# A decoder layer on eight cores: another order of the input projection's weight blocks, and all convolution taps on VectorE

## The edit

The loads start with the eight G loads of two GLU column blocks; the first K load comes ninth. The Q loads stand mostly in pairs between K loads instead of alternating with G loads. The tail parts of x are loaded ahead of the first G units, and each part of the remaining tokens directly ahead of the K unit that uses it first. GpSimd computes no taps any more: VectorE's tap instructions take all four channel tiles of a half. The tables of tasks follow the new order: the first half's taps start after K unit 1, the second half's after K unit 7, and the convolution's sums stand one unit earlier on TensorE.

```diff
@@ -53,7 +53,6 @@
 GLU_COL0 = V_COL0 + HEADS * 2 * DH
 BV = OWN - 1 + T
 LN_DVE = 3
-CONV_DVE = 3
 HALF = D // 2
 LAST_CUTS = (0, CB, CB + CB // 2, HALF)
 
@@ -68,7 +67,7 @@
 BLOCK_UNITS = KT // UK
 
 
-LOADS = ("KGGGGG" * 2 + "KGG" + "GQ" * 4 + "K" + "QQKQQKKK" + "O" * 5 + "XOXXX"
+LOADS = ("G" * 8 + "KGGG" + "KGGQQG" + "KGGQQ" + "K" + "KQQKQQKK" + "O" * 5 + "XOXXX"
          + "V" * 8 + "OO" + "A" * 8 + "W" * 16)
 UNITS = len(LOADS) * LK // UK
 
@@ -110,7 +109,7 @@
 TAIL = 96
 REST = T - TAIL
 PARTS = ((0, 2), (2, 4), (4, 8), (8, 12), (12, 16))
-PART_AT = {("K", 0): 0, ("K", 1): 1, ("G", 2): 2, ("G", 4): 3, ("G", 6): 4, ("K", 2): 2, ("K", 4): 3, ("K", 6): 4}
+PART_AT = {(kind, n): i for kind in "GK" for i, n in enumerate((0, 1, 2, 4, 6))}
 
 
 SLOTS = 4 * TOPK
@@ -160,7 +159,7 @@
 
     kind, n = unit(u)
     i = PART_AT.get((kind, n))
-    if i is not None and (kind == "G" or n < 2):
+    if i is not None and kind == "G":
         tail(i)
     if i is not None and kind == "K":
         rest(i)
@@ -442,6 +440,7 @@
                 sp.dma_start(row_buffer(slot_of[0])[:, half], source(0)[:, half]).then_inc((first_in, raw_in[slot_of[0]])[n], 16)
             for l in range(1, UNITS // 2):
                 load_window(2 * l)
+                load_window(2 * l + 1)
                 load(l)
 
             sp.wait_ge(unit_used, UNITS)
@@ -489,30 +488,6 @@
                 pool.wait_ge(y_zg, 1)
                 nc.gpsimd.tensor_tensor(y[:, cols], y[:, cols], gb2[:, 1, cols], ALU.add).then_inc(y_pool, 1)
 
-            taps = Steps(pool, pool_tap)
-
-            def last_channels(i, t0, t1):
...
-                for tap in range(t0, t1):
-                    product = conv_pr[tap % 3][:, CONV_DVE, :]
-                    taps.wait(1)
-                    taps(nc.gpsimd.tensor_tensor(product, conv_in[:, ct, tap:tap + OWN], of_channel(tap), ALU.mult))
-                    taps.wait()
-                    add = nc.gpsimd.tensor_tensor(y_ct, product, y_ct if tap else of_channel(TAPS), ALU.add)
-                    if tap < TAPS - 1:
...
@@ -536,14 +511,7 @@
                 gather(peer_v, v_slots, v_in, j)
 
             pool.wait_ge(par_in, PARAMS)
-            mask_bias(0)
-            mask_bias(1)
-            last_channels(0, 0, TAPS)
-            for n, h in enumerate(range(2, 5)):
-                last_channels(1, 6 * n, 6 * n + 6)
-                mask_bias(h)
-            last_channels(1, 18, TAPS)
-            for h in range(5, HEADS):
+            for h in range(HEADS):
                 mask_bias(h)
             gamma_beta()
 
@@ -757,37 +725,37 @@
                 after[follow(kind, n)].append(lambda: task(*args))
 
             then("G", 1, load_parameters)
-            then("G", 10, store_bias)
-            then("G", 11, lambda_exp)
-            when_used("G", 7, keep_glu, 0, 0)
-            when_used("K", 2, gate_sigmoid, 0)
-            when_used("K", 3, first_biases)
-            when_used("G", 15, keep_glu, 0, 1)
+            then("G", 12, keep_glu, 0, 0)
+            then("G", 15, gate_sigmoid, 0)
+            then("G", 15, keep_glu, 0, 1)
+            then("G", 17, store_bias)
+            then("G", 17, lambda_exp)
+            then("G", 21, first_biases)
             then("G", 27, keep_glu, 1, 0)
-            then("K", 6, gate_sigmoid, 1)
+            then("G", 29, gate_sigmoid, 1)
             then("K", 7, keep_glu, 1, 1)
             then("K", 7, keep_queries, 0)
-            then("K", 7, keep_keys, 7, range(0, 4))
+            then("K", 9, keep_keys, 7, range(0, 4))
             then("K", 13, exps, 0)
             then("K", 14, exps, 1)
-            then("K", 15, keep_queries, 1)
             then("K", 15, keep_map, 0)
             then("K", 15, exps, 2)
             then("K", 15, keep_map, 1)
+            then("K", 15, exps, 3)
+            then("K", 15, keep_queries, 1)
             then("K", 15, keep_keys, 11, range(4, 6))
-            then("K", 15, exps, 3)
             then("K", 15, keep_map, 2)
+            then("K", 15, conv_mean)
+            then("K", 15, keep_map, 3)
             then("K", 15, exps, 4)
-            then("K", 15, keep_map, 3)
+            then("K", 15, conv_squares)
             then("K", 15, exps, 5)
-            then("X", 1, keep_map, 4)
-            then("X", 1, conv_mean)
-            then("X", 1, conv_squares)
-            then("X", 1, keep_keys, 15, range(6, 8))
             then("X", 1, conv_deviation)
             then("X", 1, conv_swish)
+            then("X", 1, keep_keys, 15, range(6, 8))
+            then("X", 1, keep_map, 4)
+            then("X", 1, exps, 6)
             then("X", 1, keep_map, 5)
-            then("X", 1, exps, 6)
             then("X", 1, exps, 7)
             then("X", 1, keep_map, 6)
@@ -1032,30 +1000,30 @@
             def then(kind, n, task, *args):
                 after[at(kind, n)].append(lambda: task(*args))
 
-            then("K", 2, glu_transposes, 0, 0)
-            then("G", 19, glu_transposes, 0, 1)
-            then("G", 27, glu_transposes, 1, 0)
+            then("G", 11, glu_transposes, 0, 0)
+            then("K", 0, glu_transposes, 0, 1)
+            then("K", 4, glu_transposes, 1, 0)
             then("K", 6, glu_transposes, 1, 1)
-            then("K", 7, turn_queries, 0)
+            then("K", 6, turn_queries, 0)
             then("K", 8, logits, 0)
             then("K", 9, logits, 1)
-            then("K", 10, turn_queries, 1)
             then("K", 10, turn_maps, 0)
             then("K", 10, logits, 2)
             then("K", 11, turn_maps, 1)
             then("K", 11, logits, 3)
+            then("K", 12, turn_queries, 1)
             then("K", 12, turn_maps, 2)
-            then("K", 12, logits, 4)
             then("K", 13, turn_maps, 3)
-            then("K", 13, logits, 5)
-            then("K", 14, turn_maps, 4)
-            then("K", 14, conv_sums, 0)
-            then("K", 15, turn_maps, 5)
-            then("K", 15, conv_sums, 1)
+            then("K", 13, logits, 4)
+            then("K", 13, conv_sums, 0)
+            then("K", 14, logits, 5)
+            then("K", 14, conv_sums, 1)
+            then("K", 15, turn_maps, 4)
             then("K", 15, logits, 6)
+            then("O", 1, turn_maps, 5)
             then("O", 2, logits, 7)
             then("O", 5, turn_maps, 6)
-            then("O", 7, turn_maps, 7)
+            then("O", 8, turn_maps, 7)
             then("V", 15, add_residual, range(0, 3))
             then("O", 15, add_residual, range(3, 4))
@@ -1192,14 +1160,14 @@
 
             def conv_taps(i, t0, t1):
 
-                half = slice(4 * i, 4 * i + CONV_DVE)
+                half = slice(4 * i, 4 * i + 4)
                 dve.wait_ge(conv_in_ok, i + 1)
 
                 def of_channel(n):
-                    return chan[:, half, n:n + 1].broadcast_to([P, CONV_DVE, OWN])
+                    return chan[:, half, n:n + 1].broadcast_to([P, 4, OWN])
 
                 def products(tap):
-                    return conv_pr[tap % 3][:, 0:CONV_DVE, :]
+                    return conv_pr[tap % 3][:, :, :]
 
                 def multiply(tap):
                     conv.wait(1)
@@ -1234,7 +1202,6 @@
 
             def conv_sum():
                 conv.wait()
-                dve.wait_ge(pool_conv, 2)
                 sum_tiles(conv_y).then_inc(cl_tiles, 1)
 
             def conv_square_sum():
@@ -1426,49 +1393,53 @@
             def when_used(kind, n, task, *args):
                 after[follow(kind, n)].append(lambda: task(*args))
 
-            then("G", 6, bias_by_distance)
-            then("G", 7, lambda_sums)
-            then("G", 13, map_signs)
-            then("G", 23, glu_value, 0)
-            then("G", 25, conv_taps, 0, 0, 4)
-            then("G", 27, conv_taps, 0, 4, 8)
-            then("G", 29, conv_taps, 0, 8, 12)
-            then("G", 31, conv_taps, 0, 12, 16)
-            then("K", 7, conv_taps, 0, 16, 23)
-            then("K", 9, conv_taps, 0, 23, 31)
-            then("K", 9, glu_value, 1)
+            then("K", 1, bias_by_distance)
+            then("K", 1, lambda_sums)
+            then("K", 1, glu_value, 0)
+            then("K", 1, conv_taps, 0, 0, 3)
+            then("G", 17, conv_taps, 0, 3, 6)
+            then("G", 19, map_signs)
+            then("G", 19, conv_taps, 0, 6, 9)
+            then("G", 21, conv_taps, 0, 9, 11)
+            then("K", 3, conv_taps, 0, 11, 15)
+            then("G", 23, conv_taps, 0, 15, 17)
+            then("G", 25, conv_taps, 0, 17, 21)
+            then("G", 27, conv_taps, 0, 21, 23)
+            then("K", 5, conv_taps, 0, 23, 26)
+            then("G", 29, conv_taps, 0, 26, 28)
+            then("K", 7, conv_taps, 0, 28, 31)
+            then("K", 7, glu_value, 1)
+            then("K", 7, conv_taps, 1, 0, 4)
             then("K", 9, query_blocks, 0)
-            then("K", 9, conv_taps, 1, 0, 2)
+            then("K", 9, conv_taps, 1, 4, 10)
             then("K", 11, softmax_start, 0)
-            then("K", 11, conv_taps, 1, 2, 8)
```

(37 more changed lines are left out.)

## What the kernel has to compute

```python
# D_MODEL 2048, SEQ 512, 8 attention heads of 2 x 64, 1024 conv channels, 31 taps; all float32
proj = x @ w_in                                   # columns: q | k | v | glu (1024, 1024, 1024, 2048)
# head group A: causal differential attention with a relative bias
logits = einsum('bhcqd,bhckd->bhcqk', q, k) * 64 ** -0.5 + bias[distance]
p = softmax(where(distance >= 0, logits, -inf))
attn = rms_norm((p[:, :, 0] - lam * p[:, :, 1]) @ v, subln_g) * (1 - lambda_init)
# head group B: GLU, causal depthwise convolution of 31 taps, LayerNorm over channels, swish
a, gate = split(proj_glu + b_glu)
h = depthwise_conv(a * sigmoid(gate), conv_w) + conv_b
conv = silu(layer_norm(h, conv_ln_g, conv_ln_b))
x = layer_norm(alpha * x + concat(attn, conv) @ w_out, ln1_g, ln1_b)
# PEER: 16 of 16384 experts for each of 8 heads, by product keys
s1, i1 = top_k(q1 @ keys1, 16); s2, i2 = top_k(q2 @ keys2, 16)     # q1, q2 = x @ peer_wq
sc, e = top_k(s1 + s2, 16)
act = gelu(einsum('td,thkd->thk', x, peer_u[e]))
x = layer_norm(alpha * x + einsum('thk,thkd->td', softmax(sc) * act, peer_v[e]), ln2_g, ln2_b)
```

## Where the time went without the edit

| | |
|---|---|
| measured, median of 3 runs | 743.35 us (741.94 to 743.48) |
| profiled execution | 743.36 us |
| its span (slowest of 8 cores; the cores are 732.6 to 741.6) | 741.6 us |
| PE busy | 542.6 us, 73% |
| DVE busy | 372.9 us, 50% |
| ACT busy | 142.7 us, 19% |
| POOL busy | 205.1 us, 28% |
| DMA | 225.44 MB, mean 304 GB/s |

### Profiler output for the unedited kernel

The page is one execution under the profiler, slowest core; times in us unless marked ns, Lnnn a source line. Parts: engine busy times, 40 slices in busy tenths (PEclk is TensorE's granted clock), DMA queues, the critical chain, the costliest instruction groups (busy, mean ns, idle before and its releaser), DMA issues.

```text
span 741.6 us, 6068 instructions; the slowest of 8 cores (732.6 to 741.6 us)
## 1 busy us (share of the span) xinstructions
PE 542.6 (73%) x2174; PEld 269.9 (36%) x2174; DVE 372.9 (50%) x672; ACT 142.7 (19%) x252; POOL 205.1 (28%) x276
## 2 busy tenths in 40 slices
PE   7999979899799999985876545554555555455554
PEld 6677646578268863532221111111111111111112
DVE  3668883997440002454375753844444444444443
ACT  4566343422542111120101010100000000000001
POOL 1001960483000000126225253343333333323301
PEclk9999989999899988886675585557655575666577
DMA  8999897469697399999999999999999999999993
GB/s 246 328 330 309 265 342 239 118 213 287 230 315 271 129 283 342 341 346 340 323 344 342 342 341 325 343 340 341 345 330 333 344 342 333 336 336 343 342 329 131
DMA packets 33518, 225.44 MB, mean 304 GB/s; under 512 B 3912, under 2 KB 4936, under 8 KB 7120
## 3 DMA queue, kind: packets, MB, share of 16 engines
q0 software_dynamic: 18432, 134.23, 53.1%
q1 hardware_dynamic: 12912, 85.20, 34.7%
q10 hardware_dynamic: 2144, 5.62, 3.5%
HBM read 224.49 MB, written 0.54 MB: 303 GB/s over the span
## 4 chain that ended last, share of the span: by engine, by line
DMA 48%; PE 36%; DVE 6%; issue 6%; ACT 2%; POOL 1%; POOLq 0%; DVEq 0%; ACTq 0%
DMA raw<-peer_u,idx 40%; PE psum L881 7%; PE psum L845 7%; PE psum L907 6%; PE psum L858 5%; DMA raw<-weights 4%; DMA raw<-peer_v,idx 3%; PE psum L871 3%; PE psum L1003 2%; PE psum L925 2%; POOL raw L521 1%; DVE junk L1410 1%; PE psum L980 1%; PE psum L990 1%; DVE raw_low L1136 1%
## 5 line engine op out<-in xcount | busy, mean ns | idle before, releaser
L1105 PE MATMUL psum<-raw,spread 128*64 128x512 f32 x512 | 206.1, 952 | 158.3 <-DMA raw<-peer_v,idx 134.8
L1410 DVE SCALAR_TENSOR_TENSOR junk<-raw,x 128x2048 f32<-128x2048 f32 x64 | 146.7, 2292 | 177.5 <-DMA raw<-peer_u,idx 177.5
L1105 PEld LDWEIGHTS psum<-raw,spread 128*64 128x64 f32 x512 | 50.2, 193 | 313.4 <-DVE spread L1419 177.8
L521 POOL DMA_INDIRECT raw<-peer_u,idx x64 | 61.3, 957 | 252.1 <-DVE junk L1410 221.4
L1136 DVE TENSOR_TENSOR raw_low<-raw,hi 128x1024 fp32r<-128x1024 f32 x56 | 69.7, 1283 | 45.1 <-ACT hi L578 45.0
L822 ACT ACTIVATE gelu<-dots 128x1 f32<-128x1 f32 x64 | 12.6, 202 | 345.7 <-DVE junk L1410 345.7
L521 POOL DMA_INDIRECT raw<-peer_v,idx x64 | 70.5, 1101 | 19.5 <-issue 19.2
L578 ACT ACTIVATE hi<-raw 128x1024 fp32r<-128x1024 f32 x56 | 56.8, 1055 | 45.3 <-DMA raw<-weights 36.6
L845 PE MATMUL psum<-actT,hi 128*128 128x512 f32 x128 | 43.3, 421 | 8.7 <-DVE raw_low L1136 5.1
L858 PE MATMUL psum<-actT,hi 128*128 128x512 f32 x128 | 41.9, 409 | 0.3 <-DVE raw_low L1136 0.3
L871 PE MATMUL psum<-hi,actT 128*94 128x512 f32 x128 | 40.0, 393 | 1.0 <-DVE raw_low L1136 1.0
(11 more groups left out here) (180 smaller groups left out, 604.0 us busy)
## 6 DMA issues: line engine op xcount, KB each, us to landing
raw<-weights SPq DMA_DIRECT2D x71, 1024.0 KB, 14.4
raw<-x_loads SPq DMA_DIRECT2D x4, 1024.0 KB, 11.0
x_rest<-x_restT SPq DMA_DIRECT2D x3, 832.0 KB, 16.9
bias_t<-bias_rows ACTq DMA_DIRECT2D x16, 128.0 KB, 7.0
raw<-weights SPq DMA_DIRECT2D x2, 512.0 KB, 8.8
gb<-gb_first ACTq DMA_DIRECT2D x1, 1024.0 KB, 19.3
keysT<-keys_t ACTq DMA_DIRECT2D x1, 1024.0 KB, 10.8
raw<-peer_u,idx POOLq DMA_INDIRECT x64, 22.2
```

The source lines that it names most:

```text
L521: nc.gpsimd.indirect_dma_start(row_buffer(slots[s]), None, table[0], bass.IndirectOffsetOnAxis(idx[:, j:j + 1], 0)).then_inc(arrived[s], 16)
L1105: last = nc.tensor.matmul(psum[h * OWN:(h + 1) * OWN, ACC[b], :], spread[:, j % SPREADS, :], row_buffer(v_slots[j % len(v_slots)])[:, (2 * ...
L1410: nc.vector.scalar_tensor_tensor(junk[:, j % 2, :], row_buffer(u_slots[s]), 1.0, x1[:, :], ALU.mult, ALU.mult, accum_out=dots[:, j:j + 1]) ...
```

## Measured

Run time went up by 1.2%.

| | before | after |
|---|---|---|
| measured, median | 743.29 us (741.94 to 743.48) | 751.48 us (750.81 to 752.64) |
| ratio, 95% interval | | 1.0116 [1.0098, 1.0134] |
| span of the profiled execution, slowest core | 741.6 us | 749.0 us |
| last K product ends, median of 8 cores | 184.5 us | 192.8 us |
| first O product, median of 8 cores | 191.3 us | 200.3 us |

The change made the kernel 8.6 us slower: that is the ratio's part of 743.3 us; the two medians are 8.2 us apart. The medians by stage in this text are read from the timelines of all eight cores, from one profiled execution of each kernel.

What follows compares the result with a forecast made beforehand. The prediction took TensorE, with three holes, to bound the kernel up to the first O unit. Terms: -11.0 us for two closed holes, +5.1 at the start, about +0.5 for VectorE, given as -5.5: 738 us, range 731 to 747.

Steps and rivals of the forecast that it cites:

- Both terms that it lost: Wider hole at the start, 5.1 us lost, and VectorE's extra tap work, about 0.5 us lost.
- the larger half of its gain: TensorE's wait between last K and first O product closes: 6.8 us of the 11.0 us gain.
- the hole where G and Q loads alternate: TensorE's 4.2 us idle from 100 to 125 us, weights used faster than they come; claimed to close.
- the hole ahead of the first O product: TensorE's idle from last K product (185.3 us) to first O product (192.1 us); claimed to close, 6.8 us.
- the start costs 5.1 us: Before the first K product: 11.1 MB loaded ahead, split by 41 us; TensorE does 21.8 us of work, not 26.9.
- My strongest way to the other side: TensorE at low clock during the first eight loads, or VectorE behind through taps; both: about 750 us; slower 0.22.
- 0 to 3 us of new waits of TensorE for a split part: VectorE's added tap work, mostly hidden, makes TensorE wait 0 to 3 us for splits; about 0.5 counted.
- GpSimd's taps cost VectorE a quarter more in each instruction: VectorE's 124 tap instructions grow from 192 to 256 elements, a quarter over 0.27 us each, some 9 us in all.
- later stages follow one to one: Everything after the first O product shifts by the same time, since last stages' transfers start when slots come free.

## Review

### Why the prediction was wrong

The prediction was 738 us, 5.5 us faster, in a range of 731 to 747. The kernel took 751.5 us, 8.6 us more than before (ratio 1.0116). (The prediction's terms, 11.0 us gained, 5.1 and 0.5 lost, add up to 5.4.) Both terms that it lost were too small, and the larger half of its gain did not come.

**The main cause.** TensorE bounds the projection stage, and the change feeds it worse in its first 75 us. It begins with eight G loads, each of which brings only 2.7 us of products in a transfer of 3.1 us (1 MB at 338 GB/s), and hangs tasks in the queues of ScalarE and VectorE that wait for products just made, ahead of the splits that TensorE needs next. Its idle time up to 75 us rose from 5.8 to 17.9 us. With one K load put back in front (and the parts of x in their old order with it) and the first half's gating and taps put later, and the rest of the change kept, the kernel was only 1.2 us slower than before (ratio 1.0016 [1.0003, 1.0028]): these two account for 7.4 of the 8.6 us. With the gating and taps put later alone it was 5.6 us slower (1.0076 [1.0054, 1.0099]), so they are worth about 3 us in the changed order, and the K load in front on top of them another 4.4. The K load alone, where the gating's wait fell between G units without a K unit, gained nothing (1.0140): the two parts depend on each other, are shown together, and the split holds only for this order of adding them.

**Step: the hole where G and Q loads alternate (4.2 us between 100 and 125 us) closes. Right.** There TensorE had waited 3.9 us, up to 106.1 us, for a split whose weights came too late; after the change it is busy without a gap from 74 us to the end of K unit 7.

```profile
106.08 1.22 PE L845 MATMUL psum<-actT,hi 128*128 128x512 f32 x2 [3.87 <-DVE raw_low L1136]
```

**Step: the hole ahead of the first O product closes, 6.8 us. Wrong.** It became 7.7 us. I counted only that the sums of the convolution stand one unit earlier on TensorE, and did not follow the chain through ScalarE's queue. The sum of squares was ready at 188.3 us, but the square root stood behind the exponential of head 5 and two splits and started at 192.8. The Trainium skill says of ScalarE, VectorE and GpSimd that their queues are strict FIFO (PSUM — Partial Sum Buffer, Engine vs sequencer instructions); the trace agrees: the square root, whose input was ready, began 4.5 us late. And an earlier O product was not enough by itself: with the square root and what follows it moved ahead in ScalarE's queue the first O product came 5.3 us earlier, and the time stayed (1.0127), since the first X product, which waits for the last head's map, stayed where it was. That edit also delayed the load of the last head's bias, for which this map then waited; whether the 6.8 us can be had with that load in its place is open.

**Step: the start costs 5.1 us. Too small.** Idle time up to 46 us rose by 6.6 us. I put the first K product at 41 us, from the bytes ahead of it; it came at 45.6 (median of the cores). 1.9 us of the difference is ScalarE waiting in its queue for TensorE's last G product, to copy it out of PSUM, before it splits the remaining tokens: with that copy put behind K unit 1 the first K product came at 43.7, and the kernel was 6.5 us slower than before instead of 8.6 (the intervals overlap). Besides, on the slowest core the granted clock was 0.87 from 25 to 50 us: from 26.5 to 29.9 us, behind a wait of 3.5 us, it was at the low level (0.50), and the products there stand 0.43 us apart instead of 0.23. My strongest way to the other side named both the low clock and VectorE falling behind, with a total of about 750 us, and gave them together with all other ways 0.22.

**Step: 0 to 3 us of new waits of TensorE for a split part because VectorE has more to do, 0.5 in the sum. Too small.** They were 5.5 us, all between 60 and 74 us. I held VectorE's total against TensorE's time, where the order decides: VectorE was idle for 3.6 us just before, waiting in its queue for the transposes behind K unit 0, and then did the gating and eleven taps between the splits of six G units. A G unit lasts 1.4 us on TensorE; its split takes 1.2 us, and two to three taps at 0.67 us come on top for every two units. With the gating put behind G unit 21 and the taps behind K unit 3, where a unit lasts 5.5 us, 0.4 us of waits were left up to 75 us.

**Step: GpSimd's taps cost VectorE a quarter more in each instruction, some 9 us in all. Right for one instruction, wrong in all.** A wide instruction takes 0.34 us instead of 0.27, as foretold. But while GpSimd did its taps, the narrow ones had taken 0.38. The narrow products and sums took 25.3 and 25.7 us in the kernel before, the wide ones 27.5 and 25.0 after: 1.5 us more, and VectorE's whole busy time is 372.5 us instead of 372.9. In the kernel before with this one change the time was 2.6 us [1.2, 3.9] longer, so it is a small part of the loss.

**Step: later stages follow one to one. Right, if measured at X.** Over seven kernels the time moved with the first X product to within 1.2 us, from +1.4 to +10.9 us. The first gather came 9.0 us later than before (321.1 instead of 312.2 us, medians), but its time is a poor measure of the end: on two cores of the kernel before, with a granted clock of 0.81 between 275 and 325 us, it was issued 8 to 9 us later than the others' median, and one of these has a span of 741.6 us against 740.8 for a core that issued it at 312.8. DMA was already full from 275 us on, in both kernels. What counts is the bytes moved by then: 2.9 MB less by 325 us, which is 8.7 us at 338 GB/s.

**The sum.** On the slowest cores the idle time up to the end of K unit 7 rose by 8.2 us (6.6 at the start and 5.5 behind it, less the 3.9 of the hole that closed), and TensorE was busy 1.7 us longer. From there to the last K product the changed kernel took 1.4 us less, and ahead of O it lost 0.9. That is 9.4 us at the first O product (192.1 and 201.6 us), and 9.4 at the first X product.

### What to carry to other kernels

Where weights stream into an engine-bound stage, as here, try to start with a load that brings much compute per byte (here 11 us of products in 3.1 us of transfer, against 2.7), because the first microseconds have no stock to live on. Before you count a hole as closed, follow every instruction of the chain through the in-order queue that holds it, and see what stands ahead of it and what else waits behind it: a task that waits for a fresh result belongs where the engine it feeds has several units of work in stock, and not between units that last about as long as their split. And in a kernel whose second half is limited by DMA, count bytes moved at the moment when DMA fills up, not when a late stage starts.

### What the runs showed of the hardware

GpSimd can be shut out by a dense run of VectorE's instructions. Adding the mask to a bias tile takes GpSimd 1.1 us at the least; in the changed kernel the first two such additions took 22.35 us together (from 67.4 to 90.0 us, in which VectorE was busy 22.11 of the 22.60 us with splits and taps, each with both inputs in SBUF), and the first alone 20.3 us. Before (above) and after (below), GpSimd's timeline:

```profile
63.86 1.28 POOL L472 TENSOR_TENSOR bias_t<-bias_t,pars 128x512 f32<-128x512 f32 x1 [60.79 <-DMA bias_t<-bias_rows]
67.72 1.10 POOL L472 TENSOR_TENSOR bias_t<-bias_t,pars 128x512 f32<-128x512 f32 x1 [2.58 <-DMA bias_t<-bias_rows]
```

```profile
67.43 22.35 POOL L471 TENSOR_TENSOR bias_t<-bias_t,pars 128x512 f32<-128x512 f32 x2 [64.37 <-DMA bias_t<-bias_rows]
```

Six of the eight cores show it (21.3 to 24.4 us). On the other two both additions took 1.1 to 1.2 us: the first came 3 to 5 us earlier, among taps, and one tap beside it took 1.32 us instead of 0.42. What decides which engine waits is not shown. With the taps moved later the two additions took 31.2 us. The Trainium skill says that a VectorE instruction with two SBUF inputs contends with a GpSimd instruction that reads SBUF (SBUF — State Buffer, Who interferes with whom); the trace agrees, and shows one short instruction that waited for a whole run of them. It cost nothing here, as the masked bias was needed only much later. The slowdown goes both ways: while GpSimd did its taps, a multiply and an add of 192 elements took VectorE 0.76 to 0.77 us (163.09 to 163.85 us in the timeline before) instead of 0.54; the wide pair without GpSimd takes 0.67.
